# Adding expert rows one weight slab earlier, and rounding the slab ahead of the expert work

## The chip, the core and the metric

One core of one Trainium2 chip runs the whole program. Its engines are TensorE (PE in the rows, its weight loads PEld), VectorE (DVE), ScalarE (ACT), GpSimd (POOL) and SyncE (SP); 16 DMA engines move data between main memory and the on-chip memories. Each engine runs its own list of instructions in order and waits on semaphores for the others. The metric is device time in microseconds (us): 3571.26 is the median of three runs of the kernel before, which lie between 3559.31 and 3571.74.

## The reference, cut to what matters

The reference is two blocks over 512 tokens of width 1024. The first ends in an expert layer: each token picks 16 experts for each of 8 heads out of 16384 and adds up their rows.

```python
def chunk(args):
    hc, ec, gc = args
    u_sel = jnp.take(u, ec, axis=0)
    act = jax.nn.gelu(jnp.einsum('chkd,cd->chk', u_sel, hc), approximate=False) * gc
    v_sel = jnp.take(v, ec, axis=0)
    return jnp.einsum('chk,chkd->cd', act, v_sel)
...
for l in range(DEPTH):
    h = h + 0.5 * swiglu(rmsnorm(h, ffn1_norm[l]), ffn1_w_gate[l], ffn1_w_up[l], ffn1_w_down[l])
    h = h + hybrid_mixer(rmsnorm(h, mix_norm[l]), pos, k_top, w_in[l], w_ret_out[l], w_att_out[l], w_mix_out[l])
    h = h + 0.5 * swiglu(rmsnorm(h, ffn2_norm[l]), ffn2_w_gate[l], ffn2_w_up[l], ffn2_w_down[l])
```

The second block (the loop above, one layer) is a gated feed-forward layer, a mixer of retention and sparse attention, another feed-forward layer. Both are in float32 with accuracy to match: each weight is split into a rounded part and a remainder, and a product takes three matmuls.

## The kernel before, in words

**Slabs.** All weights come as slabs of 128 x 1024 floats (512 KB), in one long order. SP issues the load of slab n once PE has begun slab n-5 (six landing buffers). ACT rounds a slab (line 1479, `split_ahead`) once it has landed and PE has begun the slab three before it (four buffers of rounded slabs). DVE subtracts to get the remainder (line 2340, `slab_remainder`). PE then multiplies a slab in 24 matmuls (line 735).

**Picks.** 512 times, POOL gathers 128 rows of 2048 floats (1 MB, line 3328): for 128 pairs of token and half, expert rows `u` and `v` side by side, into one of seven slots. DVE multiplies `u` with the token and sums up (`dot`, line 2647). ACT makes the coefficient out of it (lines 1793 and 1798, `coefficient`), and a diagonal matrix of it (line 1805). PE adds the row `v` by a matmul with that diagonal (`weigh`, line 1093), two picks at a time; the slot is then free for the gather seven picks on. Every third pick is added on DVE instead (`add_row`, line 2803). Every 64 picks the sums are read out of PSUM (`add_sums`, line 2819) and turned (line 1106).

**The woven stage.** The first 256 picks run in a stage of their own. The other 256 are woven into the first half (256 tokens and 16 learned ones) of the second block: up and gate products of the feed-forward layer (44 slabs), its down products (24), the mixer (125), and the second feed-forward layer. A turn t is one slab. Each engine has a function that it calls once for a turn, and there does its share of the slabs and of the picks: `point()` on ACT (line 1854) and on DVE (line 2821), `slab()` on PE (line 1149). `woven_by(t)` is the number of picks that belong to turn t: t + 4, and in the mixer one more every fifth turn. In the kernel before:

- DVE at turn t: the dots up to `woven_by(t)`, then the remainder of slab t+3, then its own rows up to `woven_by(t - 2)`.
- ACT at turn t: the coefficients up to `woven_by(t - 1)`, then the rounding of slab t+3.
- PE ahead of slab t: the rows up to `woven_by(t - 3)`.

At the three norms in the stage PE also adds what is due later (`filled_norm`), to fill its own wait. Between the turns DVE and ACT do what belongs to the products: the gate's tanh on ACT (line 1899), its product with up on DVE (lines 2884 and 2888, which frees one of only three PSUM banks that the products of this stage use), rope, softmax and so on.

Of the kernel before, what the change touches and what calls it, by code (L numbers as in the profile page):

```python
# [185 lines left out]
BLOCK1 = FIRST + len(AGAIN)  # L186
BLOCK2 = 4 * FT + 2 * 3 * KT + 5 + 12 * RET_HEADS + 6 * KT + 3 * ATT_HEADS
SLABS = BLOCK1 + 2 * BLOCK2
# [14 lines left out]
def woven_by(t):  # L203

    if t < 0:
        return 0
    mixing = min(max(t + 1 - UP_AND_DOWN, 0), BLOCK2 - 2 * UP_AND_DOWN)
    return min(WOVEN, t + 4 + mixing // 5)


def turn_after(n):

    return next(t for t in range(BLOCK2) if woven_by(t - 3) >= n)


BOUNDS = [GROUP * (j + 1) for j in range(WOVEN // GROUP)]
TURN = [turn_after(n) for n in BOUNDS]
assert TURN[-1] + 4 < BLOCK2, TURN


def held(n, t):

    for bound, turn in zip(BOUNDS, TURN):
        if n > bound and t < turn + 3:
            return bound
    return n


def added_by(t, behind=3):

    return held(woven_by(t - behind), t)


def rows_by(t):

    return held(woven_by(t - 2), t)


def by_dve(n):

    return n >= PURE and n % GROUP % 3 == 2 and n % GROUP < GROUP - 2
# [53 lines left out]
def rounded_with(q):  # L295

    return q + 1 - (len(WHOLE) if q >= WHOLE.stop else 0)
# [50 lines left out]
def build(nc, slabs_d, xT_d, memT_d, metaT_d, vecs_d, consts_d, consts16_d, subk_d, wi_d, peer_uv_d, out_d,  # L348
          n_slabs):
    ctx = ExitStack()  # L350
    with ctx:
# [1090 lines left out]
        def _(act):  # L1442
# [405 lines left out]
            def coefficients(n):  # L1848

                while woven[0] < n:  # L1850
                    coefficient(PURE + woven[0])
                    woven[0] += 1

            def point():

                nonlocal turned
                t = place[0]
                place[0] += 1
                if t < BLOCK2:
                    coefficients(woven_by(t - 1))  # L1860
                if BLOCK1 + t + 3 < SLABS:
                    split_ahead()
                if t < BLOCK2:
                    if t in TURN:
                        turned = acc.take()
                        if t < TURN[-1]:
                            acc.take(), acc.take()
# [358 lines left out]
        def _(dve):  # L2226
# [109 lines left out]
            def slab_remainder(q):  # L2336

                j, r = q % READY, q % LOW
                dve.wait_ge(slab_rounded, rounded_with(q))
                dve.tensor_tensor(slab_l[:, r, :], raw[:, r, :], slab_h[:, j, :].bitcast(F32), ALU.subtract)\  # L2340
                    .then_inc(slab_ready[j], 1)
# [479 lines left out]
            def point():  # L2821

                t = place[0]
                place[0] += 1
                if t < BLOCK2:
                    while woven[0] < woven_by(t):
                        dot(PURE + woven[0])
                        woven[0] += 1
                if BLOCK1 + t + 3 < SLABS:
                    slab_remainder(BLOCK1 + t + 3)  # L2830
                if t < BLOCK2:
                    while added[0] < rows_by(t):
                        if by_dve(PURE + added[0]):
                            add_row(PURE + added[0])
                        added[0] += 1
                    if t in TURN:
                        add_sums(QT + TURN.index(t), sums)
                        turned_at[0] = acc.take()
                        if t < TURN[-1]:
                            sums[:] = [acc.take(), acc.take()]  # L2840
                    if t - 2 in TURN:
                        add_rows(QT + TURN.index(t - 2), turned_at[0])
# [648 lines left out]
```

## Time and profile before

| what | value |
|---|---|
| median of three runs | 3571.26 us (3559.31 to 3571.74) |
| the profiled execution, own time | 3559.31 us |
| its span, first to last instruction | 3557.5 us |
| PE busy | 3178.7 us (89%) |
| DVE busy | 2558.9 us (72%) |
| ACT busy | 1521.9 us (43%) |
| POOL busy | 804.5 us (23%) |
| mean granted clock of PE | 0.960 |
| read from main memory | 910.98 MB, 259 GB/s over the span |

The rest of 1.8 us lies around the span. A busy PE is no proof that PE bounds the time, as its matmuls overlap. The woven stage runs from about 1475 to 2565 us of the span; its windows are given as us from the span's start.

### The profile page before, as it was taken

What the parts mean: (1) busy time and instruction counts of PE and PEld (TensorE: products, weight loads), DVE (VectorE), ACT (ScalarE), POOL (GpSimd) and SP (SyncE); (2) the same over time, 40 slices, a digit from 0 to 9 for tenths busy, and PEclk for the clock granted to TensorE, in tenths of its full rate; (3) what the DMA queues carried; (4) which work ended last, traced back from release to release, by engine and by line L of the source; (5) the groups of instructions that cost most, each with busy time, mean ns of one, the idle gap of its engine ahead of it and who ended that gap; (6) DMA issues with size and microseconds to landing.
All of it is one profiled execution on the core that took longest, in us unless ns stands there. A gap on an engine that the chain in (4) does not pass through costs nothing.

```text
span 3557.5 us, 50300 instructions
## 1 busy us (share of the span) xinstructions
PE 3178.7 (89%) x18818; PEld 2500.9 (70%) x18818; DVE 2558.9 (72%) x4577; ACT 1521.9 (43%) x3103; POOL 804.5 (23%) x577
## 2 busy tenths in 40 slices
PE   7998889968887777799889999878999999999898
PEld 6886669844352111588767776767899988998898
DVE  6998243687776878688778777878866577668665
ACT  3222234245443333455444444545545444444443
POOL 1001236124435656323222233122200000000000
PEclk9999999989999999899899999889999999999999
DMA  3332224569999999799889899879956844453464
GB/s 124 95 94 77 71 83 142 181 257 414 411 411 413 421 402 415 278 416 416 335 339 348 318 393 407 297 289 362 365 178 190 267 132 137 134 181 102 145 187 154
DMA packets 185564, 923.56 MB, mean 260 GB/s; under 512 B 21776, under 2 KB 27152, under 8 KB 119520
## 3 DMA queue, kind: packets, MB, share of 16 engines
q0 software_dynamic: 73728, 536.90, 37.2%
q1 hardware_dynamic: 99248, 358.66, 30.2%
q10 hardware_dynamic: 12352, 24.87, 2.2%
q8 instruction: 146, 2.39, 0.3%
q14 instruction: 90, 0.74, 0.1%
HBM read 910.98 MB, written 9.37 MB: 259 GB/s over the span
## 4 chain that ended last, share of the span: by engine, by line
PE 60%; DVE 13%; DMA 13%; issue 5%; ACT 5%; POOL 3%; ACTq 0%; DVEq 0%; SPq 0%; POOLq 0%
PE psum L735 48%; DMA buffer_float<-in_peer_uv,buffer_uint 9%; PE psum L1093 5%; DMA raw_slabs<-in_slabs 4%; DVE buffer_float L2647 3%; POOL buffer_float L3328 2%; DVE slabs_remainder L2340 2%; ACT slabs_rounded L1479 1%; PE psum L1316 1%; DVE buffer_float32r L2246 1%; DVE buffer_float L2803 1%; PE psum L1301 1%; DVE norm_recip_root L2254 1%; DVE buffer_float L2300 1%; PE psum L1313 1%
## 5 line engine op out<-in xcount | busy, mean ns | idle before, releaser
L735 PE MATMUL psum<-buffer_float32r,slabs_rounded 128*128 128x256 f32 (+2 forms) x9568 | 1956.6, 304 | 79.7 <-POOL slabs_remainder L3313 30.1
L735 PEld LDWEIGHTS psum<-buffer_float32r,slabs_rounded 128*128 128x128 f32 x9568 | 1547.4, 192 | 234.5 <-issue 118.8
L735 PE MATMUL psum<-buffer_float32r,slabs_remainder 128*128 128x256 f32 (+2 forms) x4784 | 1440.8, 301 | 0.0
L2340 DVE TENSOR_TENSOR slabs_remainder<-raw_slabs,slabs_rounded 128x1024 fp32r<-128x1024 f32 x601 | 732.6, 1222 | 350.1 <-ACT slabs_rounded L1479 338.0
L735 PEld LDWEIGHTS psum<-buffer_float32r,slabs_remainder 128*128 128x128 f32 x4784 | 920.1, 192 | 29.4
L3328 POOL DMA_INDIRECT buffer_float<-in_peer_uv,buffer_uint x512 | 656.9, 1283 | 1253.0 <-PE psum L1093 704.6
L1479 ACT ACTIVATE slabs_rounded<-raw_slabs 128x1024 fp32r<-128x1024 f32 x662 | 694.9, 1054 | 550.6 <-PE psum L735 407.1
L1093 PE MATMUL psum<-buffer_float,buffer_float 128*64 128x512 f32 x1728 | 613.5, 623 | 192.1 <-ACT buffer_float L1805 173.6
L2647 DVE CUSTOM_DVE_ANT_0 buffer_float<-buffer_float,buffer_float 128x1024 f32<-128x1024 f32 x512 | 624.2, 1222 | 213.7 <-DMA buffer_float<-in_peer_uv,buffer_uint 197.4
L1093 PEld LDWEIGHTS psum<-buffer_float,buffer_float 128*64 128x64 f32 x1728 | 157.1, 140 | 550.6 <-issue 526.3
L1793 ACT ACTIVATE buffer_float<-buffer_float 128x1 f32<-128x1 f32 x512 | 101.8, 199 | 491.0 <-DVE buffer_float L2647 472.2
L3313 POOL TENSOR_TENSOR slabs_remainder<-raw_slabs,slabs_rounded 128x1024 fp32r<-128x1024 f32 x61 | 147.4, 2428 | 494.0 <-ACT slabs_rounded L1479 493.7
L735 PE MATMUL psum<-slabs_rounded,buffer_float32r 128*128 128x512 f32 (+1 forms) x608 | 181.9, 385 | 14.1 <-issue 12.2
L1805 ACT ACTIVATE buffer_float<-fixed,buffer_float 128x64 f32<-128x64 f32 x432 | 150.4, 348 | 40.7 <-ACT buffer_float L1798 1.5
L1463 ACT ACTIVATE buffer_float32r<-buffer_float 128x256 fp32r<-128x256 f32 (+3 forms) x224 | 104.0, 482 | 138.9 <-DVE buffer_float L2300 43.9
L2384 DVE SCALAR_TENSOR_TENSOR buffer_float<-buffer_float,vecs,buffer_float 128x512 f32<-128x512 f32 x232 | 158.9, 745 | 0.0
L1798 ACT ACTIVATE buffer_float<-buffer_float,buffer_float 128x1 f32<-128x1 f32 x512 | 150.9, 295 | 16.8
L735 PEld LDWEIGHTS psum<-slabs_rounded,buffer_float32r 128*128 128x128 f32 x608 | 111.9, 194 | 48.6 <-issue 24.6
L2246 DVE TENSOR_TENSOR buffer_float32r<-buffer_float,buffer_float32r 128x256 fp32r<-128x256 f32 (+2 forms) x224 | 124.0, 567 | 17.9 <-ACT buffer_float32r L1463 16.0
L735 PE MATMUL psum<-slabs_remainder,buffer_float32r 128*128 128x512 f32 (+1 forms) x304 | 115.2, 379 | 0.0
L2803 DVE SCALAR_TENSOR_TENSOR buffer_float<-buffer_float,buffer_float,buffer_float 128x1024 f32<-128x1024 f32 x76 | 97.3, 1280 | 0.0
L743 PE MATMUL psum<-buffer_float,raw_slabs 128*128 128x256 f32 x320 | 73.3, 385 | 0.7 <-DVE buffer_float L2300 0.7
(214 smaller groups left out, 2052.1 us busy)
## 6 DMA issues: line engine op xcount, KB each, us to landing
raw_slabs<-in_slabs SPq DMA_DIRECT2D x682, 512.0 KB
buffer_float<-in_peer_uv,buffer_uint POOLq DMA_INDIRECT x512
buffer_float<-kept ACTq DMA_DIRECT2D x4, 874.5 KB, 6.0
buffer_float<-rows ACTq DMA_DIRECT2D x12, 256.0 KB, 10.5
xT<-in_xT ACTq DMA_DIRECT2D x4, 512.0 KB, 5.5
buffer_float<-in_consts ACTq DMA_DIRECT2D x8, 256.0 KB
kept<-buffer_float ACTq DMA_DIRECT2D x4, 512.0 KB
buffer_float<-kept ACTq DMA_DIRECT2D x2, 875.0 KB, 6.8
```

The costliest lines, as they stand in the source:

```text
L735: m = pe.matmul(out, a, b, start=start and j == 0, stop=stop and j == 2)
L1093: m = pe.matmul(psum[j * H64:(j + 1) * H64, b, :], diag[:, slot, :], uv_rows[slot][:, D + q * 512:D + (q + 1) * 512], start=first, stop=last)
L1479: act.activation(slab_h[:, j, :], raw[:, r, :], ACT.Copy).then_inc(slab_rounded, 1)
L1798: act.activation(coefs[:, slot:slot + 1], acts[:, slot:slot + 1], ACT.Copy, scale=gate)\
L1805: act.activation(diag[:, slot, :], stacked, ACT.Copy, scale=coefs[:, slot:slot + 1])\
L2246: dve.tensor_tensor(dst, src, high.bitcast(F32), ALU.subtract).then_inc(split, 1)
L2340: dve.tensor_tensor(slab_l[:, r, :], raw[:, r, :], slab_h[:, j, :].bitcast(F32), ALU.subtract)\
L2384: step(dve.scalar_tensor_tensor(out=acc, in0=cfp[:, h, t:t + S], scalar=w, in1=acc, op0=ALU.mult, op1=ALU.add))
L2647: dve.tensor_tensor_reduce(uv_rows[slot][:, 0:D], uv_rows[slot][:, 0:D], hrow[g], 1.0, 0.0, ALU.mult, ALU.add, dots[:, slot:slot + 1]).the ...
L2803: ins = dve.scalar_tensor_tensor(out=out_rows, in0=v, scalar=c, in1=out_rows, op0=ALU.mult, op1=ALU.add)
L3313: pool.tensor_tensor(slab_l[:, r, :], raw[:, r, :], slab_h[:, j, :].bitcast(F32), ALU.subtract)\
L3328: pool.indirect_dma_start(uv_rows[slot], None, peer_uv_d, bass.IndirectOffsetOnAxis(eidx[n // GROUP][:, n % GROUP:n % GROUP + 1], 0))\
```

## The change

PE adds rows one turn earlier: ahead of slab t those up to `woven_by(t - 2)`. The turns at which a group of 64 is read out move with it, from 63, 118, 171, 230 to 62, 117, 170, 229. On ACT the rounding of slab t+3 comes ahead of the coefficients of turn t, and on DVE the remainder of slab t+3 ahead of the dots of turn t. No instruction that computes is added or taken away.

```diff
@@ def turn_after(n):
-    return next(t for t in range(BLOCK2) if woven_by(t - 3) >= n)
+    return next(t for t in range(BLOCK2) if woven_by(t - 2) >= n)
@@
-def added_by(t, behind=3):
+def added_by(t, behind=2):
     return held(woven_by(t - behind), t)
@@ ScalarE, point()
-                if t < BLOCK2:
-                    coefficients(woven_by(t - 1))
                 if BLOCK1 + t + 3 < SLABS:
                     split_ahead()
                 if t < BLOCK2:
+                    coefficients(woven_by(t - 1))
                     if t in TURN:
@@ VectorE, point()
+                if BLOCK1 + t + 3 < SLABS:
+                    slab_remainder(BLOCK1 + t + 3)
                 if t < BLOCK2:
                     while woven[0] < woven_by(t):
                         dot(PURE + woven[0])
                         woven[0] += 1
-                if BLOCK1 + t + 3 < SLABS:
-                    slab_remainder(BLOCK1 + t + 3)
-                if t < BLOCK2:
                     while added[0] < rows_by(t):
```

On DVE, in the first feed-forward layer, one pair of turns of the kernel before stands as follows (2647 is a dot, its second row reads the sum; 2340 a slab's remainder; 2803 a row added on DVE; 2884 and 2888 the gate's product with up, 2246 its remainder):

```order
L2647 ISA buffer_float_114,buffer_float_109<-buffer_float_114,buffer_float_99 128x1024
L2647 ISA buffer_float_109 128x1
L2340 TENSOR_TENSOR slabs_remainder<-raw_slabs,slabs_rounded 128x1024
L2803 SCALAR_TENSOR_TENSOR buffer_float_106<-buffer_float_112,buffer_float_111,buffer_float_106 128x1024
L2647 ISA buffer_float_115,buffer_float_109<-buffer_float_115,buffer_float_99 128x1024
L2647 ISA buffer_float_109 128x1
L2340 TENSOR_TENSOR slabs_remainder<-raw_slabs,slabs_rounded 128x1024
L2884 SCALAR_TENSOR_TENSOR buffer_float_130<-buffer_float_130,psum 128x272
L2888 SCALAR_TENSOR_TENSOR buffer_float_131<-psum,buffer_float_130 128x272
```

The same place on DVE with the change (each line number is one or two lower):

```order
L2339 TENSOR_TENSOR slabs_remainder<-raw_slabs,slabs_rounded 128x1024
L2646 ISA buffer_float_114,buffer_float_109<-buffer_float_114,buffer_float_99 128x1024
L2646 ISA buffer_float_109 128x1
L2802 SCALAR_TENSOR_TENSOR buffer_float_106<-buffer_float_112,buffer_float_111,buffer_float_106 128x1024
L2339 TENSOR_TENSOR slabs_remainder<-raw_slabs,slabs_rounded 128x1024
L2646 ISA buffer_float_115,buffer_float_109<-buffer_float_115,buffer_float_99 128x1024
L2646 ISA buffer_float_109 128x1
L2882 SCALAR_TENSOR_TENSOR buffer_float_130<-buffer_float_130,psum 128x272
L2886 SCALAR_TENSOR_TENSOR buffer_float_131<-psum,buffer_float_130 128x272
```

The remainder has moved ahead of the dot in each turn, so that a dot now stands last before the gate's product. On ACT, the same part of the program before (1479 rounds a slab; 1793, 1798 and 1805 make coefficient and diagonal; 1899 is tanh, 1463 rounds the hidden tile):

```order
L1793 ACTIVATE buffer_float_110<-buffer_float_109 128x1
L1798 ACTIVATE buffer_float_111<-buffer_float_110,buffer_float_108 128x1
L1805 ACTIVATE buffer_float_105<-fixed,buffer_float_111 128x64
L1479 ACTIVATE slabs_rounded<-raw_slabs 128x1024
L1899 ACTIVATE buffer_float_130<-psum 128x272
L1463 ACTIVATE buffer_float32r<-buffer_float_131 128x272
```

And with the change:

```order
L1479 ACTIVATE slabs_rounded<-raw_slabs 128x1024
L1793 ACTIVATE buffer_float_110<-buffer_float_109 128x1
L1798 ACTIVATE buffer_float_111<-buffer_float_110,buffer_float_108 128x1
L1805 ACTIVATE buffer_float_105<-fixed,buffer_float_111 128x64
L1898 ACTIVATE buffer_float_130<-psum 128x272
L1463 ACTIVATE buffer_float32r<-buffer_float_131 128x272
```

The rounding, which may have to wait for its slab or for PE, now stands ahead of the coefficient of the same turn.

## Rows read from the trace of the kernel before

**Rows 1.** The page: the chain that ended last, by engine
```profile
PE 60%; DVE 13%; DMA 13%; issue 5%; ACT 5%; POOL 3%; ACTq 0%; DVEq 0%; SPq 0%; POOLq 0%
```

**Rows 2.** Windows: length, busy PE, PEld, DVE, ACT, POOL; clock, DMA share, GB/s
```profile
1475.00:1490.00 15.00, 12.58 (x78) 10.39 (x78) 14.48 (x22) 9.53 (x22) 1.75 (x2) 0.87 0.40 113
1490.00:1720.00 230.00, 223.35 (x1594) 190.14 (x1593) 191.77 (x271) 117.80 (x270) 71.61 (x62) 1.00 1.02 412
1720.00:2080.00 360.00, 328.55 (x1883) 255.24 (x1882) 270.87 (x417) 162.30 (x340) 87.43 (x76) 0.92 0.87 332
2080.00:2230.00 150.00, 138.07 (x830) 107.81 (x829) 120.26 (x183) 71.89 (x163) 48.67 (x40) 0.95 1.01 411
2230.00:2440.00 210.00, 173.47 (x1086) 137.81 (x1085) 161.51 (x285) 106.91 (x239) 45.19 (x40) 0.89 0.78 295
2440.00:2562.00 122.00, 115.04 (x866) 98.56 (x866) 107.94 (x157) 64.52 (x152) 34.54 (x31) 1.00 1.00 406
```

**Rows 3.** DMA queues and issues, 1490 to 1720: packets, MB, share of 16 engines
```profile
q0 software_dynamic: 8697, 63.40, 67.3%
q1 hardware_dynamic: 8414, 30.64, 33.2%
...
raw_slabs<-in_slabs SPq DMA_DIRECT2D x61, 512.0 KB
```

**Rows 4.** POOL's timeline at the stage's start: start, us, what [idle before]
```profile
1487.94 1.50 POOL L3328 DMA_INDIRECT buffer_float<-in_peer_uv,buffer_uint  x1 [40.05 <-PE psum L1093]
```

**Rows 5.** ACT's timeline at the same place, the first pair's second diagonal
```profile
1479.81 0.35 ACT L1805 ACTIVATE buffer_float<-fixed,buffer_float 128x64 f32<-128x64 f32 x1
```

**Rows 6.** PE's timeline at the same place, the first pair
```profile
1484.61 2.54 PE L1093 MATMUL psum<-buffer_float,buffer_float 128*64 128x512 f32 x8 [2.42 <-DVE buffer_float L2888]
```

**Rows 7.** ACT's timeline, 1563 to 1568
```profile
1564.52 0.20 ACT L1793 ACTIVATE buffer_float<-buffer_float 128x1 f32<-128x1 f32 x1
1564.76 0.30 ACT L1798 ACTIVATE buffer_float<-buffer_float,buffer_float 128x1 f32<-128x1 f32 x1
1565.14 0.35 ACT L1805 ACTIVATE buffer_float<-fixed,buffer_float 128x64 f32<-128x64 f32 x1
1567.32 1.06 ACT L1479 ACTIVATE slabs_rounded<-raw_slabs 128x1024 fp32r<-128x1024 f32 x1 [1.83 <-DMA raw_slabs<-in_slabs]
```

**Rows 8.** PE's timeline: a slab's first matmul, and the pair added behind it
```profile
1567.91 0.41 PE L735 MATMUL psum<-buffer_float32r,slabs_rounded 128*128 128x272 f32 x2
...
1571.00 0.65 PE L1093 MATMUL psum<-buffer_float,buffer_float 128*64 128x512 f32 x2
```

**Rows 9.** DVE's timeline, 1560 to 1567
```profile
1560.88 1.23 DVE L2340 TENSOR_TENSOR slabs_remainder<-raw_slabs,slabs_rounded 128x1024 fp32r<-128x1024 f32 x1 [0.40 <-ACT slabs_rounded L1479]
1562.02 0.43 DVE L2884 SCALAR_TENSOR_TENSOR buffer_float<-buffer_float,psum 128x272 f32<-128x272 f32 x1
...
1566.99 1.22 DVE L2647 CUSTOM_DVE_ANT_0 buffer_float<-buffer_float,buffer_float 128x1024 f32<-128x1024 f32 x1
```

**Rows 10.** Waits, 1475 to 2565: who for whom, us in total, times, longest
```profile
ACT slabs_rounded L1479 <- DMA raw_slabs<-in_slabs: 128.1, 82, 5.4
...
DVE slabs_remainder L2340 <- ACT slabs_rounded L1479: 98.6, 92, 7.3
...
ACT buffer_float L2077 <- DVE buffer_float L3189: 37.9, 6, 9.6
ACT norm_recip_root L1936 <- DVEq L3031: 23.5, 4, 7.4
...
ACT buffer_float32r L1463 <- DVE buffer_float L3239: 20.6, 4, 6.4
...
ACT buffer_float L1879 <- DVE xT L3249: 15.5, 4, 5.6
PE psum L1093 <- ACT buffer_float L1805: 13.6, 9, 4.4
```

**Rows 11.** Waits, 1720 to 2080
```profile
DVE buffer_float L2647 <- DMA buffer_float<-in_peer_uv,buffer_uint: 22.3, 13, 4.1
```

## The prediction, made blind

> **What bounds the kernel now.** I read the page first, for the share of the engines in the chain: PE has 60% of it, DVE and DMA 13% each [rows 1]. So PE is the engine to watch, but what holds it changes from stage to stage. Only the woven stage is touched by the change, so the second view is a table of windows over it [rows 2]. The reader is to look at the last three columns. In two windows of feed-forward products (1490 to 1720 and 2440 to 2562) and in the attention part (2080 to 2230) the DMA share is 1.00 to 1.02, with 406 to 412 GB/s: the transfers are full, and the stage can go no faster than they do. Together that is 230 + 150 + 122 = 502 us. In the two others (360 + 210 = 570 us) the share is 0.87 and 0.78, while PE is busy for 328.55 + 173.47 = 502 us and idle for 68 us.
>
> In the first full window 61 slabs are issued in 230 us, 3.77 us for a turn [rows 3]. PE's own need is close to that: the slab that starts at 1567.91 ends, by the start of the pair behind it, at 1571.00, 3.1 us [rows 8]; a pair is eight matmuls, and two are shown in 0.65 us, some 0.5 us for two as they overlap, so near 1.9 us for each three turns. That is 3.1 + 0.64 = 3.74 us a turn. So PE and the transfers are nearly one bound there, and neither gets shorter: the change moves no byte and no matmul out of the program.
>
> **What the change moves, part by part.**
>
> *Rows added a turn earlier.* A gather waits for the row seven picks back. Before, the pick of turn n was added ahead of slab n; now ahead of slab n-1. But its successor in that slot is then due one turn earlier as well. The loop from adding to adding is seven picks before and after, so in a steady stretch nothing is won: the picks are turned by one place against the slabs. What is won is at restarts, where the gathers had stopped. At the start of the stage POOL stands idle for 40.05 us until the first pair is added, at 1487.94 [rows 4]; the pair starts at 1484.61 [rows 6]. The DMA share is 0.40 there [rows 2]. The first pair now comes ahead of slab 2, not slab 3, before the wait of 2.42 us [rows 6] and a slab, 3.1 us: at 1479.1. There its second diagonal is not ready: it was made by 1480.16 [rows 5], and the remainder that now stands ahead of the dots makes it 1.15 us later, 1481.3. So the pair starts 3.3 us earlier. At a free share of 0.6 that is 2.0 us of transfers taken out of the window that is full behind it. After the second and third norm PE again goes turns without a row, three before and two now. The third norm leads into the last full window; I take 1.5 us for it (the share in that window is 1.00 with 406 GB/s against 412 in the other, 1.4% of 122 us, 1.7 us). The second leads into a window that is not full: nothing. Sum: -3.5 us. At least it is zero, at most the three restarts at a turn of 3.77 us each, 11.3 us.
>
> *The coefficient behind the rounding, and needed a turn sooner.* On ACT the coefficient costs 0.20, 0.30 and 0.35 us, 0.95 from the first start to the last end, and the rounding 1.06 [rows 7]. In the full windows ACT rounds a slab when it lands: it waited 1.83 us for this one, and 82 such waits make 128.1 us [rows 7, 10]. This is what now stands ahead of the coefficient. The diagonal that was ready at 1565.49 would be ready at 1567.32 + 1.06 + 0.95 = 1569.33, and PE now wants it at 1567.91 instead of 1571.00 [rows 7, 8]: PE waits 1.4 us. It waits it once, not in every turn: the landings are paced by the transfers, PE is shifted against them by 1.4 us, and from there on both keep the same pace. At the end of the stage, where PE alone is left, the shift remains: +1.4 us. At least it is zero (if PE has already been shifted by another wait), at most once for each full window, 4.2 us.
>
> *The remainder ahead of the dot.* DVE waits for the rounding 92 times in the stage, 98.6 us [rows 10]. Before, a dot stood in front of that wait and used it; now it stands behind. Where DVE had to wait, what follows the turn starts later by a dot, 1.22 us less its overlap, 1.15 us [rows 9]. In the feed-forward products that is the gate's product with up, which was started directly after the remainder [rows 9] and frees a bank of which there are three. This too is a single shift in a full window; it runs beside the shift of the coefficients, so I count only what is longer, none. Where DVE does not wait, the order of the two costs nothing.
>
> *Queues.* SP's loads are issued when PE begins a slab; they follow PE's shift of 1.4 us and have some three turns to land. POOL waits for the rows and issues nothing else.
>
> *In the two windows that are not full* (570 us), the diagonals were ready long before they were used: going through the timelines of PE and ACT from 1720 to 2440, some fifty pairs, I find 10 to 20 us in hand at about half of them, since ACT makes a coefficient two turns before PE asks for it. Of that a slab (3 us) and the rounding with the coefficient (2 us) go. At about a dozen pairs too little is left, by 0.3 to 8 us, 24 us in all. Most of it is not new time: a PE that waits ahead of one slab instead of the next has that slab's work left to fill the wait it had there (nine waits for a diagonal make 13.6 us before [rows 10]), and it may overtake ACT later. I take an eighth, +3 us. Against it stand dots that no longer wait for their gather, which has one turn more to land before its dot: 22.3 us of waits in the first of the two windows [rows 11]. DVE is not what PE waits for at most of these; I take -3 us, an eighth as well.
>
> Bounds of these unknowns: from rows, the waits that could come are at most one rounding and one coefficient at the places where ACT waits for DVE (below, 36 us), and what could go is at most those 22.3 us. No reason excludes either.
>
> Sum: -3.5 + 1.4 + 3 - 3 = -2.1 us, and I round to -3 for a restart's shorter idling of PE. The profiled execution took 3559.3 us, the fastest of three, 12.0 under their median. So 3556 for a run like it, and 3568 as a median.
>
> **A rule weighed.** Rows 3 show the two queues of gathers and slabs with 67.3% and 33.2% of the engines' time while both have work. The sum above lets more gathers stand in line without making the slabs later. The Trainium skill (DMA: Bandwidth & Descriptors, Queues, rings and completion order) says that each DMA engine takes turns between the queues that have work, a packet at a time. By that rule one more waiting gather does not lengthen the slabs' wait, and the shift stays at 1.4 us; if instead transfers were served in the order of issue, each slab would stand behind one more gather of 1 MB, an estimate of 2.5 us at 412 GB/s, once, and the sum would be near zero. The trace's two to one fits taking turns, but the demand of the two is two to one as well, so it doesn't decide.
>
> **The rivals.**
>
> *Slower: the engines are tied too tightly (26%).* PE could run ahead of ACT by nearly a turn more than it now can. ACT waits for DVE's work between the turns at 6 + 4 + 4 + 4 = 18 places with 97.5 us in all [rows 10]: softmax, the retention norm, the merged tiles, the stream. When ACT is freed there, it must now round and make a coefficient before PE can add its pair and go on: 1.06 + 0.95 = 2.0 us at each, 36 us if PE has nothing in hand at any. It turns the sign from the third such place and passes 0.5% (18 us) from the tenth or eleventh. For it speaks that DVE is busy for 75 and 77% of these windows [rows 2]; against it the 10 us and more in hand at half of the pairs. With 80% of them in effect, 29 us: 3568 + 29 = 3597.
>
> *Faster: the room in the slots counts (28%).* If the mixer is held by late gathers through DVE, the 22.3 us of waits [rows 11] go, and what the transfers then do earlier shortens the full attention window by one pick, 1.05 MB at 411 GB/s, 2.5 us: 3568 - 25 = 3543. For it speaks the share of 0.87 beside 22.3 us of waits for gathers; against it that the loop over seven slots stays as long.
>
> *That it does not do what it says* would need the order on the engines to be as before; it isn't.
>
> **How the numbers follow.** Forecast 46%, 3568, with a range of its own of 3553 to 3585. Of the slower case's 26% some lies within 0.5% and is made up by the forecast's own upper edge. What a measurement can tell from no change is about 0.5%, 18 us. So faster 0.28, same 0.46, slower 0.26. The range takes in both rivals to a little past their prices, since the bounds of 11.3, 22.3 and 36 us are those of single terms, and the median of few runs moves by some us: 3533 to 3603.
>
> **What would show it.** Right: the first gather of the stage about 3.5 us earlier; DMA shares of the full windows unchanged and their turns still 3.77 us; DVE's waits for gathers from 1720 to 2080 well under 22.3 us, its waits for the rounding in the stage over 98.6 us; PE's waits for a diagonal up, in many short ones. Wrong: turns of the feed-forward windows over 3.85 us with a DMA share below 1 (the shift is then paid in every turn), or windows of the mixer that are over 15 us shorter or longer.

## The result and the profile after

The change makes the kernel slower: 3620.50 us is the median of four runs (3614.74 to 3626.57), 3565.68 that of the kernel before in the same session (3559.31 to 3571.74; its fourth run, 3560.09 us, brought the median down from the 3571.26 that the forecast started from). The ratio is 1.0154, with a 95% interval of 1.0126 to 1.0183: some 55 us, where the prediction had a gain of 3 and a range that ended at 3603. The profiled execution spans 3623.2 us, 65.7 more than the one before; that one was the fastest of its runs, so the traces differ by more than the medians.

The windows of the kernel after, in the same stretches and columns as [rows 2] (length, busy PE, PEld, DVE, ACT, POOL; granted clock, DMA share, GB/s):

```profile
1490.00:1720.00 230.00, 207.62 (x1437) 173.60 (x1434) 176.63 (x254) 107.02 (x248) 64.35 (x57) 0.97 0.97 384
1720.00:2080.00 360.00, 326.21 (x1838) 252.94 (x1837) 262.10 (x408) 150.58 (x324) 85.41 (x74) 0.91 0.84 318
2080.00:2230.00 150.00, 125.61 (x802) 99.56 (x803) 107.66 (x145) 67.22 (x148) 43.75 (x37) 0.95 0.91 364
2230.00:2440.00 210.00, 170.13 (x1048) 131.67 (x1049) 156.84 (x284) 106.62 (x233) 45.71 (x41) 0.92 0.79 301
2440.00:2562.00 122.00, 103.52 (x711) 85.29 (x710) 96.98 (x148) 59.66 (x138) 33.29 (x29) 0.93 0.89 349
```

The two full feed-forward windows are no more full: the share of the DMA engines fell from 1.02 and 1.00 [rows 2] to 0.97 and 0.89, and PE, the other engine that might bound them, is less busy too (223.35 to 207.62 us). Both stand idle more, so neither bounds these windows now: the engines wait for one another. The table of DMA issues for 1490 to 1720 says the same in turns:

```profile
raw_slabs<-in_slabs SPq DMA_DIRECT2D x55, 512.0 KB, 8.5
```

55 slabs in 230 us are 4.18 us a turn, 3.77 before [rows 3]. The waits of the kernel after, 1475 to 2565 (who for whom, us in total, times, longest):

```profile
ACT slabs_rounded L1479 <- PE psum L735: 245.3, 101, 6.7
DVE slabs_remainder L2339 <- ACT slabs_rounded L1479: 225.9, 132, 19.2
ACT slabs_rounded L1479 <- DMA raw_slabs<-in_slabs: 103.8, 48, 5.3
PE psum L1093 <- ACT buffer_float L1805: 89.5, 41, 14.3
...
DVE buffer_float L2646 <- DMA buffer_float<-in_peer_uv,buffer_uint: 2.2, 4, 1.4
```

Against [rows 10]: DVE's waits for the rounding went from 98.6 to 225.9 us and PE's for a diagonal from 13.6 us at 9 places to 89.5 at 41. ACT waits for PE ahead of a rounding 101 times (36 before), and ACT's waits for a landing became fewer (82 to 48). DVE hardly waits for a gather any more (2.2 us; 22.3 in the mixer's first window alone before [rows 11]), and it did not help. Where the time is lost is read from the norms' first matmul (line 822) in both traces: the kernel after is 2.7 us late when the stage begins, 26.6 at the norm of 1744.8, 57.1 at that of 2426.3 and 64.9 at 2608.1. (The 2.7 us are not the change's: every other trace here, sixteen in all, enters the stage 1.0 to 4.4 us later than this one of the fastest run of before.) So about 24 us go in the first feed-forward layer, 30 in the mixer, 8 in the second layer.

### The profile page after: what moved, and what is told of

It is laid out like the page before. It is cut to its first block, busy times and chain, and to the rows that moved or that the text cites. A ratio compares the mean times of both kernels' runs of the same rounds, so it can differ in the third digit from the quotient of the medians.

```text
span 3623.2 us, 50298 instructions
## 1 busy us (share of the span) xinstructions
PE 3195.1 (88%) x18818; PEld 2506.2 (69%) x18818; DVE 2557.0 (71%) x4577; ACT 1520.6 (42%) x3103; POOL 798.5 (22%) x577
## 4 chain that ended last, share of the span: by engine, by line
PE 60%; DMA 13%; DVE 13%; ACT 6%; issue 5%; POOL 3%; ACTq 0%; DVEq 0%; POOLq 0%
PE psum L735 47%; DMA buffer_float<-in_peer_uv,buffer_uint 7%; PE psum L1093 7%; DMA raw_slabs<-in_slabs 5%; DVE buffer_float L2646 3%; ACT slabs_rounded L1479 2%; POOL buffer_float L3326 2%; DVE slabs_remainder L2339 1%; PE psum L1316 1%; DVE buffer_float32r L2245 1%; DVE norm_recip_root L2253 1%; ACT buffer_float L1805 1%; PE psum L1301 1%; ACT buffer_float L1798 1%; DVE buffer_float L2802 1%
## 5 line engine op out<-in xcount | busy, mean ns | idle before, releaser
L1093 PE MATMUL psum<-buffer_float,buffer_float 128*64 128x512 f32 x1728 | 634.8, 647 | 268.7 <-ACT buffer_float L1805 254.7
L1093 PEld LDWEIGHTS psum<-buffer_float,buffer_float 128*64 128x64 f32 x1728 | 164.6, 143 | 632.1 <-issue 610.5
L1898 ACT ACTIVATE buffer_float<-psum 128x256 f32<-128x256 f32 (+1 forms) x88 | 33.9, 385 | 98.0 <-PE psum L735 98.0
## 6 DMA issues: line engine op xcount, KB each, us to landing
buffer_float<-rows ACTq DMA_DIRECT2D x12, 256.0 KB, 10.1
```

Source lines behind the costliest of these rows:

```text
L1093: m = pe.matmul(psum[j * H64:(j + 1) * H64, b, :], diag[:, slot, :], uv_rows[slot][:, D + q * 512:D + (q + 1) * 512], start=first, stop=last)
```

## The experiments

Three parts make the change. Below, P is "PE adds a turn earlier", A "ACT rounds ahead of the coefficients", D "DVE's remainder ahead of the dots". Each time is a median of 4 to 10 runs, each ratio is to runs of the kernel before in the same session.

### Each part alone, and two together

```diff
# P (p_only)
-    return next(t for t in range(BLOCK2) if woven_by(t - 3) >= n)
+    return next(t for t in range(BLOCK2) if woven_by(t - 2) >= n)
-def added_by(t, behind=3):
+def added_by(t, behind=2):
# A (a_only), ScalarE's point()
-                if t < BLOCK2:
-                    coefficients(woven_by(t - 1))
                 if BLOCK1 + t + 3 < SLABS:
                     split_ahead()
                 if t < BLOCK2:
+                    coefficients(woven_by(t - 1))
# D (d_only), VectorE's point()
+                if BLOCK1 + t + 3 < SLABS:
+                    slab_remainder(BLOCK1 + t + 3)
                 if t < BLOCK2:
                     while woven[0] < woven_by(t):
                         dot(PURE + woven[0])
                         woven[0] += 1
-                if BLOCK1 + t + 3 < SLABS:
-                    slab_remainder(BLOCK1 + t + 3)
```

P alone. 

> Rows on PE one turn earlier alone; ACT and DVE in the old order. The theory of a closed loop (PE's pair waits for a coefficient that stands behind a rounding, and the rounding waits for PE): the coefficient still stands ahead of the rounding, so there is no loop; between 10 us faster and 3 us slower than before, PE's waits for a diagonal at most 35 us in the stage against 95.7 with the whole change. Rival one (the dots behind the remainder cost it): the same here, no loss. Rival two (the room in the slots counts): 5 us or more faster.

A alone. 

> ACT's coefficients behind its rounding alone. Loop: PE still asks for them three turns later, so a full slab stands in between; 0 to 12 us slower than before. Rival one (dots behind the remainder): no loss here.

D alone. 

> DVE's dots behind its remainder alone. Loop: ACT still makes the coefficients ahead of its rounding and PE asks for them late; 0 to 10 us slower than before. Rival one (a dot no longer fills DVE's wait for the rounding, and what follows on DVE comes 1.15 us later at each turn): 30 to 50 us slower, most of the whole change.

P and A. 

> Rows earlier and ACT's coefficients behind the rounding; DVE in the old order. Loop: these two close it, the dot only lengthens it; 25 to 45 us slower than before, PE's waits for a diagonal 60 us or more in the stage. Rival one: no loss worth naming, under 10 us.

Measured: P alone 3553.93 us, ratio 0.998 (0.9968 to 0.9991). A alone 3551.04, 0.9968 (0.9957 to 0.9978). D alone 3688.99, 1.0352 (1.0327 to 1.0377). P and A 3577.59, 1.0038 (1.0024 to 1.0051). The kernel before beside them: 3562.08. Only P's time came as expected (its waits for a diagonal, 37.0 us, a little over the 35 allowed); A was to be 0 to 12 us slower, D at most 50 us slower by any of its theories, and P with A by 25 to 45, so the loop as it was drawn then was not yet the right one. Two parts are each a little faster and 15 us slower together; the third, taken as free, costs 127 us by itself. D's timelines show why. ACT, and then DVE, of the kernel with D alone (start, us, instruction, [idle before, releaser]):

```profile
1562.21 0.20 ACT L1793 ACTIVATE buffer_float<-buffer_float 128x1 f32<-128x1 f32 x1 [2.44 <-DVE buffer_float L2647]
...
1563.20 1.06 ACT L1479 ACTIVATE slabs_rounded<-raw_slabs 128x1024 fp32r<-128x1024 f32 x1
...
1566.70 0.20 ACT L1793 ACTIVATE buffer_float<-buffer_float 128x1 f32<-128x1 f32 x1 [1.58 <-DVE buffer_float L2647]
...
1567.58 1.04 ACT L1479 ACTIVATE slabs_rounded<-raw_slabs 128x1024 fp32r<-128x1024 f32 x1
...
1564.30 1.23 DVE L2340 TENSOR_TENSOR slabs_remainder<-raw_slabs,slabs_rounded 128x1024 fp32r<-128x1024 f32 x1 [2.12 <-ACT slabs_rounded L1479]
1565.44 1.22 DVE L2647 CUSTOM_DVE_ANT_0 buffer_float<-buffer_float,buffer_float 128x1024 f32<-128x1024 f32 x1
```

The rounding that starts at 1563.20 releases the remainder at 1564.30; the dot stands behind it, at 1565.44; it releases the coefficient at 1566.70; and the next rounding stands behind that, at 1567.58. One turn is 4.38 us, and it is closed without PE and without a transfer. Both engines wait inside it, and still it sets the pace. ACT's waits show it over the stage (D alone, 1475 to 2640):

```profile
ACT buffer_float L1793 <- DVE buffer_float L2647: 407.1, 189, 4.6
...
ACT slabs_rounded L1479 <- DMA raw_slabs<-in_slabs: 1.9, 2, 1.0
```

### The other two pairs, and two other distances

The kernel with P and D is the whole change with ACT's order undone, that with A and D the whole with PE's undone. Two more change a distance:

```diff
# the whole change, and DVE's own rows a turn earlier (after_rows_early)
 def rows_by(t):
-    return held(woven_by(t - 2), t)
+    return held(woven_by(t - 1), t)
# A, and PE a turn later than before (a_behind4)
-    return next(t for t in range(BLOCK2) if woven_by(t - 3) >= n)
+    return next(t for t in range(BLOCK2) if woven_by(t - 4) >= n)
-def added_by(t, behind=3):
+def added_by(t, behind=4):
```

P and D. 

> The kernel before with two of the three parts: PE a turn earlier, and DVE's remainder ahead of the dots. ACT keeps its old order (coefficients, then rounding). Loop theory: DVE's order alone costs 127 us, because it closes a loop between ACT and DVE: the coefficient of a turn waits for the dot of the turn before, which now stands behind the remainder, which waits for ACT's rounding, which stands behind that coefficient (1.06 + 1.14 + 1.15 + 0.95 = 4.3 us a turn). PE has no part in that loop, so PE's order changes nothing: ratio 1.03 to 1.045, ACT's waits for the dot near 370 us in 170 waits. Rival (a single budget of slack, each part takes its share): about the sum of the single results, -8 + 127 = +119 us, which is hard to tell from it by the time, but ACT's waits for the dot would give way to PE's waits for the diagonal.

A and D. 

> The kernel before with ACT's and DVE's new orders, PE as before. Loop theory: with the rounding ahead of the coefficients on ACT the loop of DVE's order is open (the rounding waits for no dot any more), so most of the 127 us go: ratio 0.998 to 1.010 (-7 to +35 us), ACT's waits for the dot under 60 us. Rival (DVE's order is costly by itself, since the dot no longer fills DVE's wait for the rounding: 92 waits of which each would cost a dot of 1.15 us): +60 to +110 us, 1.017 to 1.031.

Rows early. 

> The whole change, and DVE adds its own rows a turn earlier too (up to the picks of turn t-1, not t-2, at turn t). Rival theory (slots): the whole change loses its time because DVE's own rows, which were not moved, now hold the slots (POOL waits 441 us for them, 285 before); then this gives back most of the 55 us, ratio under 1.005. Loop theory (ACT, DVE and PE are tied through diagonal and rounding): nothing of the loop is opened, and DVE now waits for a coefficient of the same turn in front of its next remainder, so no better than the change, ratio 1.013 to 1.035.

A with PE four turns behind. 

> ACT's new order alone, with PE adding rows a turn later than before (up to the picks of turn t-4 ahead of slab t). Loop theory: ACT's order alone was 11 us faster than before although ACT still waited 131 us for PE ahead of a rounding with PE waiting 24 us for a diagonal; one more turn between them takes PE's waits to under 8 us, and the time to 0 to 8 us under ACT's order alone (ratio 0.994 to 0.998). Rival (slots): each slot is held a turn longer, the gathers start later, and the time rises to 1.000 to 1.01 with DVE's waits for gathers well over the 62 us of ACT's order alone.

Measured, beside 3563.20: P and D 3694.65 us, 1.0368 (1.0351 to 1.0385). A and D 3565.16, 1.0008 (0.9997 to 1.0019). Rows early 3615.51, 1.0139 (1.0110 to 1.0169). A with four behind 3612.16, 1.0139 (1.0122 to 1.0155). The first two came as expected. The waits of A and D, 1475 to 2640:

```profile
DVE slabs_remainder L2339 <- ACT slabs_rounded L1479: 165.2, 136, 7.9
...
ACT buffer_float L1793 <- DVE buffer_float L2646: 60.7, 56, 3.9
PE psum L1093 <- ACT buffer_float L1805: 24.4, 14, 5.1
```

With A the rounding stands ahead of the coefficient that waits for the dot, and the loop of D is open: 127 us become 2. P leaves it closed (131 us; ACT's waits for the dot are still 394.6 us at 183 places). PE's waits for a diagonal rise from 52.7 us with D alone to 96.6 with P and D, at nearly the same time of the kernel (1.0352 and 1.0368): such waits alone do not say what a kernel loses. So in the whole change A repairs the worst of D. What D still costs beside A alone is 14 us (-11 to +2 or 3), and DVE's waits for the rounding rise from 98.8 us with A alone to 165.2.

Rows early takes POOL's waits for DVE's own rows from 469.3 to 216.7 us, those for PE rise from 343.6 to 588.3, and the time hardly moves: who gives a slot back last is not what costs, and the rival of the slots falls for the whole change.

A with four behind came outside both of its ranges (1.0139, where the loop theory had at most 0.998 and the slots at most 1.01). The loop theory had PE's waits nearly right (9.5 us, where it said under 8), the slots the sign of the time and DVE's waits for gathers. Its waits, 1475 to 2640:

```profile
DVE buffer_float L2646 <- DMA buffer_float<-in_peer_uv,buffer_uint: 196.7, 125, 9.4
...
PE psum L1093 <- ACT buffer_float L1805: 9.5, 5, 4.3
```

PE hardly waits for a diagonal any more, as the loop theory said, but DVE's dots now wait for gathers, 125 times, and 49 us are lost against before. The two waits pull against each other. What has to be done on ACT before the pair ahead of slab t can be counted from the code: before, all up to the rounding of slab t; with P or with A, up to that of slab t+1; with both, up to that of slab t+2, which itself waits until PE has begun slab t-1. The traces of the kernels without D, 1475 to 2640:

| kernel | pair of slab t stands behind the rounding of | PE's waits for a diagonal | PE adds ... turns behind | DVE's waits for gathers |
|---|---|---|---|---|
| A, four behind | t | 9.5 us | 4 | 196.7 us |
| before | t | 13.6 us | 3 | 59.7 us |
| A | t+1 | 24.3 us | 3 | 62.3 us |
| P | t+1 | 37.0 us | 2 | 18.1 us |
| P and A | t+2 | 86.4 us | 2 | 18.8 us |

The third column follows the second, and the fifth follows the fourth. With D the third column is larger or equal at each place (52.7 us at t, 24.4 and 96.6 at t+1, 95.7 at t+2, for D, A and D, P and D, and the whole). Why A alone gains 11 us was not tested. Its trace shows ACT's waits for a dot down from 124.4 to 32.0 us, and has most of the gain in the mixer (4.2 us between its two norms).

### The loop in the down products, and D in the mixer

The largest loss in one place is in the down products of the first layer, from 1655 us on. PE's waits there, kernel after: each of these rows is the one pair of a column of three slabs.

```profile
1660.23 3.56 PE L1093 MATMUL psum<-buffer_float,buffer_float 128*64 128x512 f32 x8 [2.90 <-ACT buffer_float L1805]
1674.68 1.94 PE L1093 MATMUL psum<-buffer_float,buffer_float 128*64 128x512 f32 x8 [2.35 <-ACT buffer_float L1805]
1687.46 3.60 PE L1093 MATMUL psum<-buffer_float,buffer_float 128*64 128x512 f32 x8 [2.37 <-ACT buffer_float L1805]
1701.94 1.94 PE L1093 MATMUL psum<-buffer_float,buffer_float 128*64 128x512 f32 x8 [2.36 <-ACT buffer_float L1805]
1714.73 3.62 PE L1093 MATMUL psum<-buffer_float,buffer_float 128*64 128x512 f32 x8 [2.38 <-ACT buffer_float L1805]
```

The waits are equal to 0.03 us from the second on, which is how a closed loop looks in a trace: no chance, no transfer. A column takes 14.45, 12.78, 14.48 and 12.79 us, 13.6 in the mean; before, six squares of the stream in a row (ACT, line 1879) came 10.1 to 12.0 us apart, 11.2 in the mean. How it is closed is in ACT's and DVE's timelines of the kernel after:

```profile
1680.03 1.06 ACT L1479 ACTIVATE slabs_rounded<-raw_slabs 128x1024 fp32r<-128x1024 f32 x1 [1.52 <-PE psum L735]
...
1681.13 1.23 DVE L2339 TENSOR_TENSOR slabs_remainder<-raw_slabs,slabs_rounded 128x1024 fp32r<-128x1024 f32 x1 [0.63 <-ACT slabs_rounded L1479]
1682.27 1.22 DVE L2646 CUSTOM_DVE_ANT_0 buffer_float<-buffer_float,buffer_float 128x1024 f32<-128x1024 f32 x1
...
1683.41 1.28 DVE L2802 SCALAR_TENSOR_TENSOR buffer_float<-buffer_float,buffer_float,buffer_float 128x1024 f32<-128x1024 f32 x1
1684.61 0.43 DVE L2900 SCALAR_TENSOR_TENSOR xT<-psum,xT 128x272 f32<-128x272 f32 x1
...
1685.08 0.43 ACT L1878 ACTIVATE buffer_float<-xT 128x272 f32<-128x272 f32 x1 [3.13 <-DVE xT L2900]
1685.41 1.04 ACT L1479 ACTIVATE slabs_rounded<-raw_slabs 128x1024 fp32r<-128x1024 f32 x1
...
1686.96 0.35 ACT L1805 ACTIVATE buffer_float<-fixed,buffer_float 128x64 f32<-128x64 f32 x1
...
1691.48 1.06 ACT L1479 ACTIVATE slabs_rounded<-raw_slabs 128x1024 fp32r<-128x1024 f32 x1 [4.17 <-PE psum L735]
...
1694.51 1.06 ACT L1479 ACTIVATE slabs_rounded<-raw_slabs 128x1024 fp32r<-128x1024 f32 x1 [1.55 <-PE psum L735]
```

PE begins a slab and so releases a rounding (1680.03); the remainder, the dot, DVE's own row and the stream's sum follow on DVE (to 1685.04); only then can ACT square the column, round, and make the diagonal (to 1687.31); PE adds the pair at 1687.46, begins the next slab behind it at 1691.0, and the next rounding starts at 1691.48. PE's slab after that, 3.0 us later, is the one that releases the rounding at 1694.51, the same place in the next column, and the loop is closed: 1680.03 to 1694.51 is 14.48 us. D lengthens it by a dot, A by a rounding, P asks for its end a turn sooner. The first test takes one link out, the square:

```diff
@@ ScalarE, the down products (after_squares_late, pa_squares_late, a_squares_late)
+                late = None
                 for k in range(KT):
                     bn = gm.take()
-                    points(3)
-                    emptied(bn)
-                    square(dst, k, x0, n)
+                    point()
+                    if late:
+                        emptied(late)
+                        square(dst, k - 1, x0, n)
+                    points(2)
+                    late = bn
+                emptied(late)
+                square(dst, KT - 1, x0, n)
@@ VectorE, point() (after_mixer_dots_first): in the mixer the order of before
+                mixing = UP_AND_DOWN <= t < BLOCK2 - UP_AND_DOWN
-                if BLOCK1 + t + 3 < SLABS:
+                if BLOCK1 + t + 3 < SLABS and not mixing:
                     slab_remainder(BLOCK1 + t + 3)
...
+                if BLOCK1 + t + 3 < SLABS and mixing:
+                    slab_remainder(BLOCK1 + t + 3)
```

> The whole change, and in the down products ACT squares a column of the stream one slab later: behind the first rounding and coefficient of the next column, no more ahead of them. Loop theory: from 1640 on the change runs in a loop of PE's column end, DVE's remainder, dot and own row, the stream's sum on DVE, ACT's square, ACT's rounding, the coefficient, the diagonal, PE's pair; the column takes 14.4 us, 11.3 before. With the square a slab later ACT waits for the stream's sum no more ahead of the diagonal, the column comes back to under 12.5 us, and the whole to +30 to +42 us (1.008 to 1.012) instead of +55. Rival (the squares have no part, it is PE's wait for slab and coefficient alone): 1.014 to 1.017.

> PE a turn earlier and ACT's new order, DVE as before, and the squares one slab later. PE and ACT alone cost 15 us against before, 12 of them by the norm at 1744.8. Loop theory: most of these 12 go: ratio 0.998 to 1.002. Rival: stays at 1.003 to 1.005.

> ACT's new order alone, which was 11 us faster than before, and the squares one slab later. Loop theory: with PE three turns behind, the loop is slack in the down products, so at most 3 us more: ratio 0.995 to 0.998. Rival (the square late delays the norm behind it): 0.998 to 1.002.

> The whole change, but in the 125 turns of the mixer DVE keeps its order of before (dots, then remainder); the feed-forward turns have the new one. The change loses 30 us between the norm at 1744.8 and that at 2426.3, PE and ACT alone 4. Loop theory: these 26 us are DVE's order in the mixer; the time is +55 - 26 = +29 us, with +4 to +8 of it in the mixer: ratio 1.006 to 1.010. Rival (the mixer's loss is PE's and ACT's own, made larger by being late already): 1.012 to 1.016.

Measured, beside 3562.45: the whole change with the squares late 3602.60 us, 1.0105 (1.0076 to 1.0134). P and A with them 3573.90, 1.0029 (1.0015 to 1.0042). A with them 3553.94, 0.9976 (0.9960 to 0.9993). The whole change with the mixer's dots first 3587.63, 1.0062 (1.0045 to 1.0080).

The late squares give the whole change some 15 us back, as expected (the two intervals overlap a little). In the trace the delay at the norm of 1744.8 falls from 26.6 to 13.9 us, and PE's pairs in the down products lose their even waits:

```profile
1668.27 1.94 PE L1093 MATMUL psum<-buffer_float,buffer_float 128*64 128x512 f32 x8
1679.94 1.94 PE L1093 MATMUL psum<-buffer_float,buffer_float 128*64 128x512 f32 x8 [1.25 <-ACT buffer_float L1805]
1692.56 1.94 PE L1093 MATMUL psum<-buffer_float,buffer_float 128*64 128x512 f32 x8 [2.21 <-ACT buffer_float L1805]
1702.90 1.94 PE L1093 MATMUL psum<-buffer_float,buffer_float 128*64 128x512 f32 x8
```

A column takes 11.5 us in the mean of these, and 11.9 with the next one; it was 13.6. The loop was that. The traces of the pairs say the same: without D (P and A) a column takes 11.7 us, without P (A and D) 11.2; without A (P and D) it takes 14.8, as ACT and DVE are then in D's own loop. For P and A most of 12 us were expected back, and nothing comes that can be told (11 us for 15, the intervals overlap, and the delay at that norm is 13.2 for 12.0 us): without the dot in it this loop wasn't what held them. For A it does nothing either. The mixer's dots first give some 30 us back, and the delay at 2426.3 falls from 57.1 to 21.7 us; at the norm ahead of the mixer it was 26.6 in both. The mixer then costs nothing, where 4 to 8 us were expected to stay. So D costs, beside P and A, about 30 us in the mixer, where DVE has softmax, rope and merged tiles to do between its turns that ACT and PE wait for, and now also waits for ACT's rounding in front of the dot. That last link, which of these between-turn works pays how much, isn't separated.

### Which turns P and A can't share

```diff
# pe_early_act_mixer: P, and A only where `mixing`; pe_early_act_ff: P, and A only where not
+                mixing = UP_AND_DOWN <= t < BLOCK2 - UP_AND_DOWN
-                if t < BLOCK2:
+                if t < BLOCK2 and not mixing:   # pe_early_act_ff: and mixing
                     coefficients(woven_by(t - 1))
                 if BLOCK1 + t + 3 < SLABS:
                     split_ahead()
                 if t < BLOCK2:
+                    coefficients(woven_by(t - 1))
# each_where_it_gains: as pe_early_act_ff on ScalarE, and PE
+def behind_at(t):
+    return 2 if UP_AND_DOWN <= t < BLOCK2 - UP_AND_DOWN else 3
```

> PE a turn earlier in the whole stage; ACT rounds ahead of the coefficients only in the mixer's 125 turns; DVE as before. Theory now: in a gate's turns ACT stands in a loop with PE (end of the gate's slab, tanh, rounding of the hidden tile, rounding of the slab, coefficient, diagonal, pair, next slab), which PE's earlier pairs and ACT's new order close together, about 0.25 us a turn; so without ACT's order there the norm at 1744.8 is back to +1 to +3 us (+12 with it), and the time is that of PE's part alone with up to 12 us more from the mixer: 0.998 to 1.002. Rival (the loss is in the mixer, where ACT waits for DVE, and the first norm's shift only comes from the stage's start): 1.003 to 1.006.

> The other half: PE a turn earlier in the whole stage, ACT's new order only in the feed-forward turns. Theory: +12 us at the norm at 1744.8 as with both, -9 to 0 in the mixer as with PE's part alone, +9 in the second feed-forward layer: ratio 1.002 to 1.006. Rival: as PE's part alone, 0.997 to 1.000.

> PE a turn earlier only in the mixer's turns, ACT's new order only in the feed-forward turns, DVE as before; so no turn has both. Theory (no turn has the closed loop, and the gains add): PE's part gained 9 us in the mixer, ACT's some 2 outside it: ratio 0.995 to 0.998. Rival (the gains come from the same waits): -5 to 0 us, 0.9985 to 1.000.

Measured, beside 3562.66: A in the mixer alone 3556.98 us, 0.9981 (0.9971 to 0.9992). A in the feed-forward turns alone 3569.30, 1.0018 (1.0008 to 1.0027). Each where it gains 3550.08, 0.9967 (0.9952 to 0.9982). Beside P (-8 us) A costs 15 us in the feed-forward turns (1.0018, where the theory's range began at 1.002 and its rival's ended at 1.000): there the two can't stand together. In the mixer the medians differ by 2 to 3 us, and the intervals overlap nearly wholly, so no cost of A is shown there. How the feed-forward turns lose it is read from a timeline, and no run takes out a link of it alone. The kernel after, which has D too, shows it with one landing. PE and then ACT:

```profile
1600.08 1.94 PE L1093 MATMUL psum<-buffer_float,buffer_float 128*64 128x512 f32 x8 [1.94 <-ACT buffer_float L1805]
...
1598.02 1.06 ACT L1479 ACTIVATE slabs_rounded<-raw_slabs 128x1024 fp32r<-128x1024 f32 x1 [3.33 <-DMA raw_slabs<-in_slabs]
...
1599.59 0.35 ACT L1805 ACTIVATE buffer_float<-fixed,buffer_float 128x64 f32<-128x64 f32 x1
...
1602.44 1.06 ACT L1479 ACTIVATE slabs_rounded<-raw_slabs 128x1024 fp32r<-128x1024 f32 x1 [1.90 <-PE psum L735]
...
1605.44 1.06 ACT L1479 ACTIVATE slabs_rounded<-raw_slabs 128x1024 fp32r<-128x1024 f32 x1 [1.53 <-PE psum L735]
```

ACT waits 3.33 us for a slab to land that PE needs two slabs later; the coefficient stands behind it, so PE waits 1.94 us. PE begins its next slab late, and now ACT waits for PE (1.90, 1.53): the roundings, and with SP's loads the landings too, are issued against PE's own start. By the trace of the kernel after ACT's tanh of the 22 gates is 3.6 us late at the third and 10.0 at the last: a little in each turn, never one shift. A caution on sizes: P and A, and P with A in the feed-forward turns only, have the same order in all 68 turns up to the norm of 1744.8, and their traces reach it 12.0 and 19.3 us late. One trace places such a loss to some 7 us, no better.

No version tried beats A alone, 11 us faster than before; "each where it gains" is its equal (0.9967 beside 0.9968). It came in its theory's range, as the sum of P's 9 us in the mixer and A's 2 outside it. In the mixer the two gains don't add: P with A there is 6 us faster than before, P alone 8.

## Why the prediction was wrong, by its own steps

- *Restarts, -3.5 us.* Its first half was right. POOL's idle time at the start fell by 3.5 us:

```profile
1487.17 1.40 POOL L3326 DMA_INDIRECT buffer_float<-in_peer_uv,buffer_uint  x1 [36.58 <-PE psum L1093]
```

  Before it was 40.05 [rows 4], and 3.3 was forecast. Nothing of it reached the end, and not only because the window behind was no longer full. With P alone POOL's idle time fell by 4.8 us and that window kept its share of 1.02, yet the kernel came to the norm of 1744.8 1.4 us late, having entered the stage 1.0 late. So no gain of this term shows in these traces.
- *The coefficient behind the rounding, +1.4 us, "once, not in every turn": the step that failed first.* It took the landings as a pace given from outside. But rounding and load are released by PE's own start, so with P and A together PE's wait comes back to PE. Measured: P and A together +15 us, where they bring -8 and -11 singly. The runs with A in one kind of turns put most of that in the feed-forward turns (15 of the 24 us by which the pair stands above P alone; the mixer's 2 to 3 are within the noise, and the rest is not placed).
- *The remainder ahead of the dot, "a single shift", "I count none", "costs nothing": the step that failed by most.* Alone it costs 127 us. Beside A it costs 14, beside P and A 40, of which about 30 in the mixer; the square taken out of the loop in the down products gives 15 back, which are A's and P's as much as D's. A dot is 1.15 us and the forecast priced the move by it. The price was that of whatever the dot now waits for and of whoever waits for the dot.
- *The mixer, +3 us, an eighth of 24.* P and A lost 4 us there by their trace. That is near the number by luck, since P alone gained 9 us there and A alone 4: the 4 us are what was left of gains, no eighth of 24. With D the mixer lost 30.
- *Dots that wait for no gather, -3 us.* The waits went, as forecast (22.3 us in one window to none listed). P alone gained 8 us, by its trace all of it in the mixer, and A with four behind shows the other side of it, +49. The *faster* rival, the room in the slots, had the mechanism right, and the size by a third: 25 was forecast. Step one's "in a steady stretch nothing is won" was wrong: a pick added a turn sooner gives its successor's gather a turn more ahead of its dot.
- *The slower rival, "the engines are tied too tightly", 29 us in the mixer, 3597.* It named the right sign and nearly the mixer's loss (30), but by PE and ACT; the runs put that loss on DVE's order. (Its text has the sign turn at the third place of 2.0 us; beside a gain of 2.1 or 3 us it turns at the second.) It had nothing in the feed-forward windows, where the other half went: these counted as bound by transfers and so as safe. A full resource doesn't shield a stretch from a new loop longer than its own pace: 4.38 us (D alone) or 13.6 for three (the whole) beside 3.77 and 11.3.
- *What would show it wrong* was named rightly: turns over 3.85 us with a DMA share under 1. They are 4.18 us and 0.97. The rule weighed, queues that take turns, decided nothing of this: the error was in neither queue.

## What to carry to other kernels

When engines hand work round in turns, write the new order as a loop and add it up before costing any single wait: from a wait through everything queued behind it on its engine, to the next engine's wait, until it comes back to the first, divided by the number of turns it goes back. If that sum is longer than the pace, each turn pays, and no share of busy time shows it: here ACT was busy for 43% and DVE for 72% of the span. Two reorders that are each free, or even gain, may spend the same slack; so price and try them in pairs, and look for waits of equal length in a row, the mark of a closed loop. The mark doesn't give the price: P and A also show it in the down products (1.30, 1.23, 1.21, 1.21 us), but with columns of 11.7 us, hardly over the 11.2 of before.

## What the runs showed of the hardware

A wait of PE cost more than its length. In the rows of the down products above, the waits are equal, but the pair behind them takes 1.94 us in one column and 3.56 to 3.62 in the next. Windows over one of each, kernel after:

```profile
1701.90:1703.90 2.00, 1.96 (x9) 0.67 (x9) 1.43 (x3) 0.00 (x0) 0.00 (x0) 1.00 1.05 432
1714.70:1718.40 3.70, 3.67 (x9) 0.99 (x10) 1.42 (x3) 0.00 (x0) 0.00 (x0) 0.54 1.01 413
```

The granted clock is 1.00 in the first, the 2.4 GHz level, and 0.54 in the second, nearly all of it at the 1.2 GHz level, after the same idle time of 2.36 and 2.38 us. The kernel with the mixer's dots first, whose first layer is the same, repeats it: after waits of 2.38 to 2.40 us its pairs take 3.60, 1.94, 3.63 and 1.94 us. The half clock makes 1.7 us more in every other column, about 0.8 of the 2.3 us that a column lost. The Trainium skill (TensorE: Matmul & The Clock Gate, HAM oscillation — how this bites in real kernels) describes a kernel whose waits between bursts of matmuls put the next burst at the half clock; by that rule a wait has to be priced with what follows it, and this trace agrees in every other column (3.60 for 1.94 us), and not in those between, whose waits are as long. The prediction had no such term: it priced each wait of PE by its length.
